# Weight casts of tile 1 issued earlier, and the last tile's first six up groups computed in column pieces while its rows are normalised

**Trace summary.** One profiled execution on the slowest core, in us unless ns is written; L12 is line 12 of the kernel. 1 busy time (PEld: TensorE's weight loads), 2 busy tenths in 40 slices (PEclk: granted clock), 3 DMA queues, 4 the chain that ended last, 5 costly groups with the idle time before them and its releaser, 6 DMA issues.

```text
span 2326.5 us, 39324 instructions; the slowest of 8 cores (2295.8 to 2326.5 us)
## 1 busy us (share of the span) xinstructions
PE 2167.4 (93%) x10926; PEld 995.5 (43%) x10926; DVE 1625.4 (70%) x2107; ACT 1323.1 (57%) x2023; POOL 635.3 (27%) x946
## 2 busy tenths in 40 slices
PE   4689987989999999999999999999999999999797
PEld 2244443434444444444444444444444444444343
DVE  7657765767877878678757977478763797335685
ACT  3543635336642677347772678726788257994260
POOL 3112661134302441134201540024400154001142
PEclk9799998999999999999999999999999999999899
DMA  8777896859756455744656457574564744435343
GB/s 219 175 187 183 165 205 171 253 135 236 213 173 226 143 167 166 224 167 162 176 158 231 149 154 194 157 234 140 164 180 114 247 142 141 116 106 182 138 152 109
DMA packets 132925, 404.46 MB, mean 174 GB/s; under 512 B 15676, under 2 KB 22972, under 8 KB 132684
## 3 DMA queue, kind: packets, MB, share of 16 engines
q1 hardware_dynamic: 98864, 285.78, 39.6%
q0 software_dynamic: 30368, 109.13, 19.2%
q10 hardware_dynamic: 3488, 7.04, 1.1%
HBM read 366.30 MB, written 73.92 MB: 189 GB/s over the span
## 4 chain that ended last, share of the span: by engine, by line
PE 77%; DMA 11%; DVE 5%; issue 4%; POOL 2%; ACT 1%; SPq 0%; DVEq 0%; ACTq 0%; POOLq 0%
PE ps L705 24%; PE ps L400 18%; PE ps L591 10%; PE ps L570 10%; PE ps L725 9%; PE ps L645 4%; DMA sb_wslot<-wtb 4%; DMA sb_wslot<-wts 3%; DMA wtb<-sb_wslot 2%; DVE sb_cn L1214 1%; PE ps L412 1%; DMA res<-sb_xr 1%; DMA out<-sb_htm 1%; POOL sb_stat L1438 1%; POOL sb_stat L1441 1%
## 5 line engine op out<-in xcount | busy, mean ns | idle before, releaser
L893 ACT ACTIVATE sb_pt<-ps 128x1024 bf16<-128x1024 f32 x576 | 573.7, 1000 | 173.9 <-PE ps L570 159.6
L705 PE MATMUL ps<-sb_hTh,sb_wslot 128*128 128x512 bf16 x2816 | 635.6, 382 | 13.1 <-DMA sb_wslot<-wts 8.3
L725 PE MATMUL ps<-sb_wslot,sb_arena 128*128 128x512 bf16 x1408 | 468.1, 383 | 21.8 <-DMA sb_wslot<-wts 19.8
L705 PEld LDWEIGHTS ps<-sb_hTh,sb_wslot 128*128 128x128 bf16 x2816 | 274.7, 98 | 348.3 <-issue 27.3
L400 PE MATMUL ps<-sb_hTx,sb_wslot 128*128 128x512 bf16 (+1 forms) x1664 | 388.9, 382 | 9.5 <-DMA sb_wslot<-wtb 9.0
L1305 DVE SCALAR_TENSOR_TENSOR sb_cc<-ps,sb_consts,sb_cc 128x511 f32<-128x511 f32 x352 | 263.0, 747 | 96.0 <-ACT sb_cc L943 80.2
L1547 POOL TENSOR_TENSOR sb_arena<-sb_cc 128x512 bf16<-128x512 f32 x176 | 227.0, 1290 | 304.3 <-ACT sb_cc L951 304.1
L570 PE MATMUL ps<-sb_qa,sb_kslot 96*128 96x512 bf16 x896 | 299.7, 382 | 4.2 <-ACT sb_pt L893 4.2
L943 ACT ACTIVATE sb_cc<-ps,sb_consts 128x512 f32<-128x512 f32 x352 | 273.2, 777 | 38.8 <-PE ps L705 32.2
L591 PE MATMUL ps<-sb_pt,sb_kslot 128*128 128x512 bf16 x896 | 294.4, 379 | 0.0
L1308 DVE SCALAR_TENSOR_TENSOR sb_cc<-ps,sb_consts,sb_cc 128x510 f32<-128x510 f32 x352 | 263.3, 748 | 37.3 <-DVE sb_cc L1305 0.9
(11 more groups left out here) (173 smaller groups left out, 2344.9 us busy)
## 6 DMA issues: line engine op xcount, KB each, us to landing
sb_wslot<-wtb SPq DMA_DIRECT2D x362, 512.0 KB, 4.5
sb_wslot<-wts POOLq DMA_DIRECT2D x70, 512.0 KB, 9.0
wtb<-sb_wslot SPq DMA_DIRECT2D x54, 512.0 KB, 8.5
sb_kslot<-kvv SPq DMA_DIRECT2D x96, 256.0 KB, 5.1
sb_kslot<-kvk SPq DMA_DIRECT2D x96, 192.0 KB, 3.7
res<-sb_xr POOLq DMA_DIRECT2D x28, 512.0 KB, 5.6
out<-sb_htm POOLq DMA_DIRECT2D x28, 512.0 KB, 5.8
sb_htm<-res POOLq DMA_DIRECT2D x28, 512.0 KB, 7.6
```

What stands on the lines that cost most here:

```text
L705: ins = pe.matmul(ps[b][:, :], lhsT=wu[:, kc * 256 + br * 128:kc * 256 + (br + 1) * 128], rhs=hTh[:, kc * T:(kc + 1) * T], start=kc == 0, ...
L725: ins = pe.matmul(ps[b][:, :], lhsT=arena[:, kc * T + s * 128:kc * T + (s + 1) * 128], rhs=wd[kc // 4][:, (kc % 4) * 512:(kc % 4 + 1) * 51 ...
L893: act.activation(out=pt[k % NP][:, 0:W], in_=ps2[1 + k % 2][:, 0:W], func=AF.Exp, scale=ATTN_SCALE).then_inc(*S.up("act_exped", ("p", j, k)))
```

**Timings so far.**

| | us |
|---|---|
| three timed runs | 2329.57, 2339.54, 2659.22 |
| median | 2339.54 |
| the profiled execution, its own time | 2328.02 |
| its span (slowest core, core 1) | 2326.5 |
| spans of the eight cores | 2295.8 to 2326.5 |
| TensorE busy, share of the span | 2167.4, 93% |
| VectorE busy | 1625.4, 70% |
| ScalarE busy | 1323.1, 57% |
| GpSimd busy | 635.3, 27% |
| share of TensorE in the chain that ended last | 77% |
| share of DMA in that chain | 11% |

**Reference program.**

```python
h = layer_norm(h, ln_in_g, ln_in_b)
t = token_mixer(h, ...)                    # pooling mixer + 8-head latent attention, gates, @ w_out
h = layer_norm(ALPHA * h + t, ln1_g, ln1_b)
f = conv_ffn(h, w_up, conv_w, conv_b, w_down)
h = layer_norm(ALPHA * h + f, ln2_g, ln2_b)

def conv_ffn(h, w_up, conv_w, conv_b, w_down):
    a = h @ w_up                           # 1024 -> 2 x 2816
    ap = jnp.pad(a, ((0, 0), (CONV_W - 1, 0), (0, 0)))
    c = ap[:, 0:L] * conv_w[0]
    for k in range(1, CONV_W):
        c = c + ap[:, k:k + L] * conv_w[k]
    c = c + conv_b
    gate, up = jnp.split(c, 2, axis=-1)
    return (jax.nn.silu(gate) * up) @ w_down
```

**Change tried.** Two parts that do not touch each other. (1) In GpSimd's program after tile 0's period, the casts that go into the slots left by tile 1's output projection and by tile 2's first input projections are issued around the mixer's inverse deviations of tile 1, ahead of the latent sums. (2) For the last tile the up groups 0 to 5 (three units) are computed in banks 0 to 5 in pieces of columns: 0 to 256 before block 2 is transposed, 256 to 384 before block 3 is, and 384 to 512 at the end; the transposes use banks 6 and 7; the period skips these six groups; and VectorE adds the residual of the next block ahead of centring the present one.

```diff
--- before.py
+++ after.py
@@ -47,6 +47,7 @@
 PAIRED = ((2, 0), (2, 1), (2, 2), (3, 0), (2, 3), (3, 1), (2, 4), (3, 2), (2, 5), (3, 3), (3, 4), (3, 5))
 C_ZERO = C_EPS + 1
 RESIDUAL_AT = (("down", 0, 4, 0), ("down", 0, 5, 1), ("down", 0, 18, 1), ("down", 0, 3, 2))
+AHEAD_UNITS = 3
 NCONST = C_ZERO + 1
 
 
@@ -667,9 +668,33 @@
                             for q in range(2):
                                 done_with((j, "w", U_WO + 2 * half + q), ("wo", j, 3, half))
 
+            def first_up_pieces(wu, lo, hi):
+
+                i = NT - 1
+                for g in range(2 * AHEAD_UNITS):
+                    jc, br = g // 2, g % 2
+                    if lo == 0:
+                        for key in banks.swap(g, ("cw0", i, jc, br)):
+                            pe.wait_ge(*S.at(key))
+                    if lo == 0 and br == 0:
+                        wu[jc] = unit((i, "w", U_UP + jc))
+                    for kc in range(8):
+                        ins = pe.matmul(ps[g][:, lo:hi], lhsT=wu[jc][:, kc * 256 + br * 128:kc * 256 + (br + 1) * 128],
+                                        rhs=hTh[:, kc * T + lo:kc * T + hi], start=kc == 0, stop=kc == 7)
+                    if hi == T:
+                        ins.then_inc(*S.up("pe_upped", ("up", i, jc, br)))
+                        BK[("up", i, jc, br)] = g
+                        if br == 1:
+                            done_with((i, "w", U_UP + jc), ("up", i, jc, 1))
+
             def last_transposes():
-                j = NT - 1
+                j, wu = NT - 1, {}
+                banks.start(6, 8, 6)
                 for s in range(4):
+                    if s >= 2:
+                        for n in range(2) if s == 2 else (2,):
+                            pe.wait_ge(*S.at(("hT", "l1", j, n, 0)))
+                        first_up_pieces(wu, *((0, 256) if s == 2 else (256, 384)))
                     pe.wait_ge(*S.at(("hb", "l1", j, s)))
                     for c in range(8):
                         if c % (4 if s == 3 else 8) == 0:
@@ -679,13 +704,17 @@
                         ins = pe.transpose(psb[b][:, c * 128:(c + 1) * 128], hnorm(j, "l1", s)[:, c * 128:(c + 1) * 128], ident[:, :])
                         if c % (4 if s == 3 else 8) == (3 if s == 3 else 7):
                             ins.then_inc(*S.up("pe_transposed", ("tr", "l1", j) + part))
-                for part in ((0, 0), (1, 0), (2, 0), (3, 0), (3, 1)):
+                for part in ((3, 0), (3, 1)):
                     pe.wait_ge(*S.at(("hT", "l1", j) + part))
+                first_up_pieces(wu, 384, T)
 
             def period(i):
                 down_bank, wd = {}, {}
-                banks.start(0, 8, 4 if i == 0 and NT > 1 else 0)
+                ahead = 2 * AHEAD_UNITS if i == NT - 1 and i > 0 else 0
+                banks.start(0, 8, 4 if i == 0 and NT > 1 else ahead)
                 for tok in ORDER[i]:
+                    if tok[0] == "up" and 2 * tok[1] + tok[2] < ahead:
+                        continue
                     if tok == ("down", 1 if i == 0 else 0, 0, 0):
                         banks.start(6, 8, 6)
                     if tok[0] == "up":
@@ -1269,16 +1298,22 @@
 
             def last_residuals():
                 j = NT - 1
-                for s in range(4):
+
+                def residual(s):
                     dve.wait_ge(*S.at(("rloaded", j, s)))
                     for half in range(2):
                         dve.wait_ge(*S.at(("wo", j, s, half)))
                         h = htm[s][:, half * 512:(half + 1) * 512]
                         dve.scalar_tensor_tensor(out=h, in0=h, scalar=2.0 * ALPHA, in1=ps[BK[("wo", j, s, half)]][:, :],
                                                  op0=ALU.mult, op1=ALU.add).then_inc(*S.up("dve_residual", ("res1", j, s, half)))
+
+                residual(0)
+                for s in range(4):
                     dve.wait_ge(*S.at(("nrm", "l1", j - 1, s)))
                     dve.wait_ge(*S.at(("res1", j, s, 1)))
                     statistics(j, "l1", s, htm[s])
+                    if s < 3:
+                        residual(s + 1)
                     center(j, "l1", s, htm[s], 2)
                     spread(j, "l1", s, htm[s], 2, hnorm(j, "l1", s), "dve_hb", ("hb", "l1", j, s))
 
@@ -1653,7 +1688,13 @@
                         load_residual(i + 1, s - 1)
                 if i + 1 < NT:
                     load_residual(i + 1, 3)
+                    if i == 0:
+                        loads_up_to((1, "w", U_WO + 1))
                     mixer_norm(i + 1)
+                    if i == 0:
+                        loads_up_to((1, "w", U_WO + 3))
+                        if NT > 2:
+                            loads_up_to((2, "w", U_INC))
             for i in range(max(NT - 2, 0), NT - 1):
                 for s in range(4):
                     pool.wait_ge(*S.at(("stored", i, s)))
```

**Outcome.** The kernel now needs 1.2% less time.

The kernel with the change takes 0.9883 of the time of the kernel before, 95% interval 0.9841 to 0.9924: 1.2% faster, 18 to 37 us of 2332 us. The forecast was 2316 us.

What follows compares the result with a forecast made beforehand. TensorE, 93% busy outside its waits in two places, was taken to bound the kernel. Tile 1's 9.5 us and the last tile's 8 us sum to 17.5 us, from about 2333 to 2316 us, between 2303 and 2330.

Steps and rivals of the forecast that it cites:

- the two waits for weights: Tile 1: TensorE's waits of 6.73 and 3.19 us should go, 9.9 us together; 9.5 us taken for tile 1.
- the low clock: Last tile: TensorE's first eight matmuls run at a low clock after waits; the first 65 take 15.96 us.
- the DMA-bound stage: Stretch after tile 1's casts: DMA 94% busy, TensorE idle 14.8 us; can gain more, later units may give some back.
- The last tile: Six up groups, lasting until about 2208 us before the change, should end near 2200, 8 us earlier.
- the first pieces of the up groups: Last tile: columns 0 to 256 fit into TensorE's waits before blocks 2 and 3.
- the last narrow piece: Last tile: columns 384 to 512 remain after the last block; 48 matmuls and 48 weight loads take 4 to 6 us.
- VectorE's order: Last tile: next residual (1.28 us) added while GpSimd works out the deviation; last block ready about 2 us earlier.
- The convolution behind the groups: Last tile, behind the six up groups: it may lag at first and catch up; no size given.
- The strongest way to the other side: Small pieces keep the clock low, weight loads cost more, tile 1 gives everything back; last tile loses 5 us: about 2345 us.

**Why the prediction was right, and which of its terms were off.**

**The main cause.** The kernel became 1.2% faster for two reasons. In tile 1, the second of the eight tiles, three casting loads of weights are issued 14 us earlier; with them 13.5 us of DMA work (8.6 us of casts, 4.9 us of the write-backs and reads that follow a cast) moved out of the stage of the up groups, in which the DMA engines were the limit, into the stage ahead of it, where they were busy for a quarter of 27 us (12.8 us gained). In the last tile TensorE computed six up groups in pieces while it would have waited for the normalised rows (7.8 us gained). With the casts alone tile 1 went from 135.4 to 124.3 us, counted from its output projection to its first down group; with the last tile's part alone the last tile went from 93.6 to 85.1 us, counted from the end of its output projection to its first down group. The full change took 122.6 and 85.8 us, so the parts add, and nothing was given back on the way from the one tile to the other (1551.0 us before, 1550.2 us after). All these are means over the eight cores.

**Tile 1: right mechanism, term too small.** The prediction took 9.5 us, essentially the two waits for weights that it could see on one core, 6.73 + 3.19 us. The eight cores gained 12.8 us. 6.0 us are the wait for the first unit of weights. 3.4 us are shorter waits in the up stage (TensorE idle 5.9 us before, 2.5 us after, mean of the cores). These 9.4 us are the waits as forecast. The term that the prediction left out is another 3.4 us, the clock: TensorE was busy for 88.5 us in that stage before and for 85.1 us after, at a mean granted clock of 0.96 and 1.00. After the idle stretch the first 48 matmuls took 12.05 us, without it 10.52 us. Another wait in the middle of the stage shows the same; of these two rows of the kernel before, eight matmuls each, the first follows a wait of 3.11 us and the second does not:

```profile
564.85 3.56 PE L705 MATMUL ps<-sb_hTh,sb_wslot 128*128 128x512 bf16 x8 [3.11 <-DMA sb_wslot<-wtb]
...
568.68 1.89 PE L705 MATMUL ps<-sb_hTh,sb_wslot 128*128 128x512 bf16 x8
```

The prediction named the low clock only for the last tile and did not count it here. For the DMA-bound stage it left both ways open, to gain more or to give some back; the runs show a gain. With only one of the three casts early, the first unit was in time and the stage behind it still took 94.4 us (94.4 before); with all three issued about 7 us earlier instead of 14, it took 93.8 us; only with all of them 14 us earlier 87.6 us (89.1 us with the casts alone). The gain follows the DMA work moved: 5.9, 7.0 and 13.5 us moved gave 6.1, 6.6 and 11.1 to 12.8 us. The DMA share in the up stage stayed at 0.94 to 0.98 throughout, and the DMA work of both stages together at 106 to 108 us. The Trainium skill, "DMA: Bandwidth & Descriptors", section "Issuing engines are not separate DMA queues", states that DMAs of all issuing engines run on the same 16 DMA engines and interleave; the traces agree as far as they go, in that with fewer casts from GpSimd in the up stage the waits for SyncE's loads shrank too (3.0 us before, 0.2 us after, mean of the cores). Part of that is no interleaving: the 3.19 us wait was for a load that SyncE could only request late, once the first cast had landed.

**The last tile: right in size, by luck in part.** The prediction took 8 us and got 7.8 us. Its claim that the first pieces of the up groups (columns 0 to 256) fit into the waits for the normalised blocks 2 and 3 was only half true: the first piece started when block 1 had been copied, 4.3 us after the end of the output projection, and took 5.4 us on the one core where the clock was full throughout, which is already 2.3 us beyond block 2, and up to 8.3 us on the others, since the clock stood at 0.50 for part of it. Blocks 2 and 3 were ready 7.4 and 12.5 us after the output projection and were transposed at 9.6 to 12.5 and 14.1 to 17.1 us, so up to 5.1 and 4.6 us late. Against this, the prediction put 4 to 6 us on the last narrow piece, 48 matmuls of 128 columns, and it took 2.8 us, 59 ns for a matmul with its weight load. The Trainium skill, "TensorE: Matmul & The Clock Gate", section "Wait — 56ns, not 53.3ns?", gives 55.6 ns from start to start for 128 columns at the full clock; the trace agrees, with 55 to 56 ns from start to start in this piece on all cores. That the two errors cancelled is luck; the mechanism, computing in pieces while TensorE would wait, was right (TensorE idle in that stretch: 13.0 us before, 5.4 us after).

**VectorE's order: a term that was not there.** With the residual of the next block added ahead of centring the present one, the prediction had the last block ready "about 2 us earlier". It was 1.7 us earlier on half of the cores and 0.2 to 1.0 us on the others, and it bought nothing: with the pieces and VectorE's old order the stretch took 85.3 us, with both 85.1 and 85.8 us. The new order alone, without pieces, gave 0.7 us. Once TensorE has the pieces to do, the normalised block is no longer what it waits for.

**The convolution behind the groups** was to lag at first and catch up; TensorE at least never waited for it: the 38 remaining groups ran in 65.78 us without a wait.

**The strongest way to the other side**, small pieces at the low clock and a give-back in tile 1, did occur in its first half: the clock was low in the first piece. It cost up to 3 us (8.3 us against 5.4 us at best), not the 13 us that it would have taken to turn the last tile's 8 us gain into a 5 us loss. The time given for this case does not follow from its terms either: no gain in tile 1 and 5 us lost in the last tile make 2338 us from 2333 us, not 2345 us.

**The size as a whole.** 17.5 us were forecast, 2316 us; the runs took 9 to 11 us less than that, and the timed runs say 18 to 37 us for the change. In the two traces tile 1 and the last tile sum to 20.6 us, and the mean span of the eight cores fell by 19.6 us (2311.2 to 2291.5 us). But the traced execution of the kernel before was a quick one: in 14 other executions this mean was 2313.7 to 2325.8 us, 2317.5 us on average. With the casts alone it was 2304.7 us (8 executions), with the last tile's part alone 2307.8 us (9), with the full change 2292.3 us (3, taken at another time). So the parts are worth 12.8 and 9.6 us, 22.4 us together, and the full change 25.2 us; by their scatter each mean is good to about 1 us, an estimate. The slowest of the eight cores, which decides a run's time, lies above that mean, by 17.4 us on average before and 13.9 us with the full change, and it scatters more. In which stretch the traced execution was quicker than the others, and whether the 2.8 us beyond the two parts have a cause, was not traced.

**What to carry to other kernels.**

Where a stage is limited by DMA and the one before it leaves the queues idle, count the gain of earlier loads by the DMA work that is moved, not by the one wait that shows first: here removing that wait alone gave its own 6 us, and the stage behind it stayed as long as before. When the time of the slowest core hides a gain of a few us, compare the mean over the cores. To a wait before TensorE add what the low clock costs behind it. Check whether a piece of filler work still fits when it runs at the lower clock, and if it fills the wait completely, don't also speed up the engine that was waited for.

**What the runs showed of the hardware that was not expected.**

A run of 48 matmuls of 128 columns, each with a weight load of its own, took 2.84 us, 59 ns each, although the weight loads of 128x128 show 98 ns each in the profile: the loads overlap so well that the narrow piece cost 0.06 us a matmul against 0.216 us for 512 columns, about its share of columns. The rows of the granted clock show the low level where TensorE had been kept waiting in between (kernel after, one core, around the first piece: stretch, length, PE, PEld, DVE, ACT, POOL, clock, DMA share, GB/s):

```profile
2164.10:2168.40 4.30, 1.01 (x16) 0.72 (x14) 4.01 (x7) 2.05 (x2) 0.55 (x2) 0.90 0.95 343
2168.40:2172.50 4.10, 4.10 (x20) 2.85 (x21) 3.92 (x5) 0.00 (x0) 0.24 (x1) 0.50 0.28 113
2172.50:2176.70 4.20, 4.20 (x34) 3.38 (x33) 2.93 (x4) 0.00 (x0) 1.87 (x2) 0.78 0.00 0
```

TensorE worked for 1.01 of 4.30 us, and then ran at 0.50, the 1.2 GHz level, for the next 4.1 us though it was busy for all of them: 20 matmuls in that time, 34 in the next 4.2 us.
